# A decoder layer with 32 experts: input low parts on two engines, a table loaded first, and another order of work for the last expert

### Which function is being tuned?

```python
xn = rms_norm(x, norm_mix_g[l])
proj = xn @ w_in[l]                       # 1024 x 5120, split in r, k, v, q, k, v and two gates
...
x = x + h @ w_out[l]
xn = rms_norm(x, norm_ffn_g[l])
x = x + hier_moe(xn, w_grp[l], b_grp[l], w_exp[l], b_exp[l], w_gate[l], w_up[l], w_down[l])

# in hier_moe, for 32 experts of width 512, two of them chosen for each token:
h = jax.nn.silu(jnp.einsum('td,edh->teh', tc, w_gate)) * jnp.einsum('td,edh->teh', tc, w_up)
h = h * cc[..., None].astype(h.dtype)
return jnp.einsum('teh,ehd->td', h, w_down)
```

### What was edited?

GpSimd makes the first two pieces of the input's low parts and VectorE the last two, between its first and second weight split. ScalarE runs one square root on one element, a constant written by VectorE, ahead of the squares of the norm. The last load of the expert stream, the down rows of expert 31, is issued as two loads of 1 MB with a semaphore each, and TensorE waits for each half on its own. For the last expert TensorE does `weigh` and the combination of expert 30, and four matmuls whose result nobody reads, before the gate and up matmuls. The result is stored in two DMAs of 512 KB, one from each of two queues. Two semaphores are merged into another to make room.

```diff
@@ -414,10 +414,14 @@
             sp.wait_ge(s["half"], 2 * PRE)
             for idx in range(7, NR):
                 load(idx)
-            for idx in range(NR, 3 * NE):
+            for idx in range(NR, 3 * NE - 1):
                 last = idx - NR
                 sp.wait_ge(s["gu" if last % 3 < 2 else "dn"], last // 3 + 1)
                 load(idx)
+            idx = 3 * NE - 1
+            sp.wait_ge(s["gu" if (idx - NR) % 3 < 2 else "dn"], (idx - NR) // 3 + 1)
+            sp.dma_start(slot_of(idx)[:, 0:HALF], wd_v[NE - 1][:, 0:HALF]).then_inc(slot_in[ORDER[idx % NR]], 16)
+            sp.dma_start(slot_of(idx)[:, HALF:CHUNK], wd_v[NE - 1][:, HALF:CHUNK]).then_inc(pre_in[0], 16)
 
             n_over = over_count(sp)
             with sp.If(n_over > 0):
@@ -426,11 +430,9 @@
                     sp.wait_ge(s["dn"], NE + i)
                     for q in range(3):
                         moe_load(q, e, q)
-            for j in range(2):
-                cols = slice(256 * j, 256 * j + 256)
-                sp.wait_ge(s["fin"], j + 1)
-                sp.dma_start(out_v[:, :, cols], xrs[:, :, cols]).then_inc(s["out"], 16)
-            sp.wait_ge(s["out"], 64)
+            sp.wait_ge(s["fin"], 2)
+            sp.dma_start(out_v[:, :, 0:512], xrs[:, :, 0:512]).then_inc(s["out"], 16)
+            sp.wait_ge(s["out"], 32)
 
         @block.gpsimd
         def _(pool):
@@ -448,7 +450,7 @@
                 pool.dma_start(rows[row:row + CT, :], v.rearrange("a (n p) -> (a n) p", p=P)).then_inc(s["vecs2"], 16)
             pool.dma_start(R(O_G, 768, p1=32), bias_consts[0:32, 0:768]).then_inc(s["biasc"], 16)
             pool.dma_start(R(O_G + 768, 8, p1=32), rel_bias[:, :]).then_inc(s["biasc"], 16)
-            for q in range(4):
+            for q in range(2):
                 pool.wait_ge(s["xhi"], q + 1)
                 pool.tensor_tensor(xl[:, 2 * q:2 * q + 2], xnT[:, 2 * q:2 * q + 2, 1:T + 1], xh[:, 2 * q:2 * q + 2].bitcast(F32),
                                    ALU.subtract).then_inc(s["xlo"], 1)
@@ -490,6 +492,8 @@
             vec_in(mu_x[0].rearrange("a (n p) -> (a n) p", p=P), V_MX, 3 * KD)
             vec_in(r_k[0].rearrange("(n b) d -> n (b d)", b=2), V_RK, CT)
 
+            act.wait_ge(s["one"], 1)
+            act.activation(st_[0:1, 15:16], st_[0:1, 14:15], ACT.Sqrt)
             junk = R(O_V, D)
             for a in range(TT):
                 act.wait_ge(x_in[a], 16)
@@ -796,8 +800,8 @@
             for i in range(2):
                 cols = slice(512 + 256 * i, 768 + 256 * i)
                 act.activation(xrs[:, :, cols], acc[2 + i][:, :].rearrange("p (a n) -> p a n", a=TT), ACT.Copy).then_inc(s["fin_a"], 1)
-                act.wait_ge(s["fin_a"], i + 1)
-                act.dma_start(out_v[:, :, cols], xrs[:, :, cols]).then_inc(s["out"], 16)
+            act.wait_ge(s["fin_a"], 2)
+            act.dma_start(out_v[:, :, 512:1024], xrs[:, :, 512:1024]).then_inc(s["out"], 16)
 
         @block.vector
         def _(dve):
@@ -814,6 +818,7 @@
                 dve.wait_ge(s[name], count)
 
 
+            dve.memset(st_[0:1, 14:15], 1.0).then_inc(s["one"], 1)
             dve.memset(xnT[:, :, 0:1], 0.0)
             dve.wait_ge(s["rms0"], 3)
             link(dve.reciprocal(st_[:, 6:8], st_[:, 4:6]))
@@ -835,8 +840,12 @@
             for q in range(4):
                 x_scaled(q)
             pre_lo(dve, 0)
+            for q in (2, 3):
+                dve.wait_ge(s["xhi"], q + 1)
+                dve.tensor_tensor(xl[:, 2 * q:2 * q + 2], xnT[:, 2 * q:2 * q + 2, 1:T + 1], xh[:, 2 * q:2 * q + 2].bitcast(F32),
+                                  ALU.subtract).then_inc(s["xlo_d"], 1)
             pre_lo(dve, 1)
-            dve.wait_ge(s["vecT"], 1)
+            dve.wait_ge(s["gmixT"], 2)
             link(dve.tensor_copy(VT, banks[1][:, 0:NVEC]))
             dve.wait_ge(s["xnT"], KD)
             link(dve.tensor_tensor(xd_, xnT[:, :, 0:T], xnT[:, :, 1:T + 1], ALU.subtract))
@@ -848,7 +857,7 @@
                 ins.then_inc(s["xmix"], 1)
                 if i == 0:
                     pre_lo(dve, 2)
-                    dve.wait_ge(s["vecmm"], 1)
+                    dve.wait_ge(s["gmixT"], 3)
                     dve.tensor_tensor(TAB, banks[0][0:H, 0:NV], R(O_G + 384, NV, p1=H), ALU.add).then_inc(s["vec"], 1)
                     dve.wait_ge(s["bt"], 2)
                     dve.tensor_copy(BT.rearrange("p c n -> p (c n)"), banks[3][:, :]).then_inc(s["bt"], 1)
@@ -1407,7 +1416,7 @@
                 ins.then_inc(s["xT"], 1)
             pe.wait_ge(s["vecs"], 16 * 6)
             pe.wait_ge(s["vecs2"], 16 * 7)
-            pe.transpose(banks[1][:, 0:NVEC], R(O_K, P, p1=NVEC), ident[0:NVEC, 0:NVEC]).then_inc(s["vecT"], 1)
+            pe.transpose(banks[1][:, 0:NVEC], R(O_K, P, p1=NVEC), ident[0:NVEC, 0:NVEC]).then_inc(s["gmixT"], 1)
 
             def passes(bank_ap, stat, mov, first, last, fresh):
 
@@ -1426,7 +1435,7 @@
                 def part(w, v, ks, first=False, last=False):
                     for k in ks:
                         if v is xl:
-                            pe.wait_ge(s["xlo"], k // 2 + 1)
+                            pe.wait_ge(s["xlo" if k < 4 else "xlo_d"], k // 2 % 2 + 1)
                         elif w is h_:
                             pe.wait_ge(s["xhi"], k // 2 + 1)
                         for a in range(2):
@@ -1521,7 +1530,7 @@
                     pe.wait_ge(s["biasc"], 32)
                     pe.wait_ge(s["gmix"], 1)
                     pe.matmul(banks[0][0:H, 0:NV], R(O_G + 768, H, p1=32), R(O_G, NV, p1=32), start=True, stop=True)\
-                      .then_inc(s["vecmm"], 1)
+                      .then_inc(s["gmixT"], 1)
                     pe.wait_ge(s["bt"], 1)
                     for ct in range(CT):
                         for j in range(NQ):
@@ -1929,17 +1938,21 @@
                     ins = pe.transpose(gu_bank[b][:, 256 + 64 * k:256 + 64 * k + 64], v[:, :, k], ident[64:128, 64:128])
                 ins.then_inc(s["hTp"], 1)
 
+            def down_half(n, b, wd, h):
+                if h == 0:
+                    pe.wait_ge(s["hTs"], n + 1)
+                    pe.wait_ge(s["wTs"], n + 1)
+                w = wd.rearrange("p (h k n) -> p h k n", h=2, k=2)
+                for k in range(2):
+                    for j in range(4):
+                        ins = pe.matmul(y_bank[b][32 * j:32 * j + 32, 0:256], hTs[:, k, h, :],
+                                        w[:, h, k, 256 * j:256 * j + 256], start=(h == 0 and k == 0),
+                                        stop=(h == 1 and k == 1), skip_group_check=True)
+                return ins
+
             def down(n, b, wd):
-                pe.wait_ge(s["hTs"], n + 1)
-                pe.wait_ge(s["wTs"], n + 1)
-                w = wd.rearrange("p (h k n) -> p h k n", h=2, k=2)
-                for h in range(2):
-                    for k in range(2):
-                        for j in range(4):
-                            ins = pe.matmul(y_bank[b][32 * j:32 * j + 32, 0:256], hTs[:, k, h, :],
-                                            w[:, h, k, 256 * j:256 * j + 256], start=(h == 0 and k == 0),
-                                            stop=(h == 1 and k == 1), skip_group_check=True)
-                ins.then_inc(s["dn"], 1)
+                down_half(n, b, wd, 0)
+                down_half(n, b, wd, 1).then_inc(s["dn"], 1)
 
             def combine(n, b, first=False):
                 pe.wait_ge(s["ysb"], n + 1)
@@ -2014,9 +2027,20 @@
               .then_inc(s["foundT"], 1)
             step(7)
             pe.wait_ge(s["ovf"], 1)
-            for e in range(8, NE):
+            for e in range(8, NE - 1):
                 step(e)
-            combine(NE - 1, 1)
+            e = NE - 1
+            weigh(e)
+            combine(e - 1, 0)
+            for _ in range(4):
+                pe.matmul(gu_bank[0][:, 0:256], ident, xrs[:, 0, 0:256], start=True, stop=True)
+            enter(e)
+            turn_hidden(e, 1)
+            landed(pe, 3 * e + 2)
+            down_half(e, 1, slot_of(3 * e + 2), 0)
+            pe.wait_ge(pre_in[0], 16 * (PRE // 2 + 1))
+            down_half(e, 1, slot_of(3 * e + 2), 1).then_inc(s["dn"], 1)
+            combine(e, 1)
 
             n_over = over_count(pe)
             with pe.If(n_over > 0):
```

More of the change, by code:

```diff
@@ L98, in build @@
             "consts consts2 w_first gain vecs vecs2 lora_w lora2 biasc xre "
-            "rms0 xsn vecT gmixT gmix xT xnT xhi xlo xmix "
+            "rms0 xsn one gmixT gmix xT xnT xhi xlo xlo_d xmix "
             "hi lo_d half projev "
-            "vecmm vec vecst hank lora lt lact loraout "
+            "vec vecst hank lora lt lact loraout "
             "sq ssum qks qkn vtT vtok score nmx prob pnorm pT pTc av avc "
```

### Where does the old version spend its time?

The page is one execution under the profiler, slowest core; times in us unless marked ns, Lnnn a source line. Parts: engine busy times, 40 slices in busy tenths (PEclk is TensorE's granted clock), DMA queues, the critical chain, the costliest instruction groups (busy, mean ns, idle before and its releaser), DMA issues.

```text
span 746.9 us, 16065 instructions
## 1 busy us (share of the span) xinstructions
PE 602.9 (81%) x7342; PEld 456.2 (61%) x7342; DVE 260.9 (35%) x489; ACT 180.6 (24%) x306; POOL 44.1 (6%) x65
## 2 busy tenths in 40 slices
PE   4999998999999999998968767867667667557655
PEld 3879987888899999675534434544444444234323
DVE  4967967955367663424101000100010001000101
ACT  6347655333454445210000000000000000000000
POOL 5300000000003000000000000000000000000000
PEclk9999999999999999999988887898889889888988
DMA  9854530300864797999999999999999999999993
GB/s 314 265 186 159 200 114 3 115 3 4 331 233 159 238 353 315 371 430 427 425 428 426 427 426 429 424 428 427 426 428 427 426 427 426 427 426 428 425 423 114
DMA packets 34033, 240.23 MB, mean 322 GB/s; under 512 B 2812, under 2 KB 8156, under 8 KB 21676
## 3 DMA queue, kind: packets, MB, share of 16 engines
q1 hardware_dynamic: 29688, 233.10, 76.2%
q10 hardware_dynamic: 3300, 4.75, 2.0%
q0 software_dynamic: 976, 1.33, 0.7%
HBM read 238.11 MB, written 2.63 MB: 322 GB/s over the span
## 4 chain that ended last, share of the span: by engine, by line
PE 49%; DMA 38%; DVE 6%; issue 4%; POOL 1%; ACT 1%; SPq 0%; ACTq 0%; DVEq 0%
PE bank L1415 21%; DMA ring<-in_w_up_dram 16%; DMA ring<-in_w_gate_dram 12%; DMA slab<-in_w_up_dram 10%; PE bank L1914 10%; PE bank L1939 3%; PE bank L1906 2%; PE bank L1948 1%; POOL xs L453 1%; PE bank L1652 1%; DVE ring L1037 1%; PE bank L1496 1%; DMA reg<-in_consts_dram 1%; DVE wl L296 1%; PE bank L1929 1%
## 5 line engine op out<-in xcount | busy, mean ns | idle before, releaser
L1914 PE MATMUL bank<-ring,reg 128*32 128x256 f32 x1248 | 133.4, 491 | 62.8 <-issue 29.0
L1914 PEld LDWEIGHTS bank<-ring,reg 128*32 128x32 f32 x1248 | 66.2, 136 | 105.0 <-issue 89.8
L1415 PE MATMUL bank<-xs,wh 128*128 128x256 f32 x608 | 112.7, 288 | 0.0
L1302 DVE TENSOR_TENSOR slab<-bank,reg 64x256 f32<-64x256 f32 x32 | 13.7, 427 | 280.0 <-ACT reg L764 279.9
L1415 PEld LDWEIGHTS bank<-xs,wh 128*128 128x128 f32 x608 | 96.0, 194 | 1.9 <-issue 1.5
L1415 PE MATMUL bank<-xs,wl 128*128 128x256 f32 x304 | 86.5, 285 | 0.0
L1914 PE MATMUL bank<-slab,reg 128*32 128x256 f32 x576 | 61.4, 494 | 30.3 <-DMA slab<-in_w_up_dram 11.6
L764 ACT ACTIVATE reg<-bank 64x256 f32<-64x256 f32 x32 | 12.0, 376 | 293.2 <-PE bank L1914 293.2
L296 DVE TENSOR_TENSOR wl<-ring,wh 128x2048 fp32r<-128x2048 f32 x28 | 65.2, 2342 | 16.7 <-ACT wh L291 16.4
L1914 PEld LDWEIGHTS bank<-slab,reg 128*32 128x32 f32 x576 | 31.3, 137 | 51.5 <-issue 46.0
L1415 PEld LDWEIGHTS bank<-xs,wl 128*128 128x128 f32 x304 | 58.8, 194 | 0.0
(11 more groups left out here) (343 smaller groups left out, 859.1 us busy)
## 6 DMA issues: line engine op xcount, KB each, us to landing
ring<-in_w_up_dram SPq DMA_DIRECT2D x20, 2048.0 KB, 38.5
ring<-in_w_down_dram SPq DMA_DIRECT2D x20, 2048.0 KB, 42.6
ring<-in_w_gate_dram SPq DMA_DIRECT2D x19, 2048.0 KB, 43.4
ring<-in_w_in_dram SPq DMA_DIRECT2D x9, 2048.0 KB, 7.9
slab<-in_w_up_dram SPq DMA_DIRECT2D x9, 2048.0 KB, 38.0
slab<-in_w_down_dram SPq DMA_DIRECT2D x9, 2048.0 KB, 43.2
slab<-in_w_gate_dram SPq DMA_DIRECT2D x9, 2048.0 KB, 44.3
reg<-in_w_gate_dram SPq DMA_DIRECT2D x4, 2048.0 KB, 45.3
```

Of the source, the lines that this page charges most:

```text
L1302: dve.tensor_tensor(hb, gu_bank[b][64:128, 0:256], sg, ALU.mult).then_inc(s["h"], 1)
L1415: ins = pe.matmul(bank_ap, stat[a], mov[b], start=(first and i == 0 and fresh), stop=(last and i == 2), skip_group_check=True)
L1914: ins = pe.matmul(gu_bank[b][32 * j:32 * j + 32, 0:256], xt[k], w[:, k, j % 2], start=(k == 0), stop=(k == KD - 1), skip_group_check=True)
```

### How long did it take before?

| | us |
|---|---|
| median of the runs | 747.79 |
| the profiled execution, its own time | 748.71 |
| its span | 746.9 |
| TensorE matmul busy | 602.9 (81%) |
| VectorE busy | 260.9 (35%) |
| ScalarE busy | 180.6 (24%) |
| GpSimd busy | 44.1 (6%) |
| HBM read, mean over the span | 238.11 MB, 322 GB/s |

### What happened to the run time?

New time over old: 0.9939, so faster.

The kernel after takes 744.37 us (median of 5 runs, 743.48 to 745.28) against 747.79 us (747.62 to 749.87, 5 runs): 3.4 us or 0.46% less by the medians. The ratio on record is 0.9939, with a 95% interval of 0.9917 to 0.9961; it is not the quotient of these two medians, which is 0.9954 and lies within the interval.

| stretch | before, us | after, us | difference |
|---|---|---|---|
| start to the last expert's gate and up matmuls | 729.75 | 727.91 | -1.84 |
| these matmuls | 5.43 | 3.87 | -1.56 |
| their end to the start of the last combination | 4.71 | 4.25 | -0.46 |
| from there to the end of the span | 7.01 | 6.87 | -0.14 |

The account below looks back on a forecast made before the run. Bound by TensorE and its feeders up to about 366 us, then by the expert weight stream; 747.8 - 1.5 (head) - 1.1 - 0.4 (tail) = 744.8 us, likeliest 744.6 with the clock kept, range 743.2 to 746.8.

Parts of the forecast that it names:

- The fillers: Before the last expert's gate and up matmuls: older combination and four matmuls fill the gap; 1.6 us if clock full, counted 1.1.
- the terms of the sum: Whole kernel: 747.8 less 1.5 for the head, 1.1 for the matmuls' clock and 0.4 for the combination, 744.8 us.
- The combination moved ahead: Tail: taking the combination out from between the last expert's gate matmuls and the transposes saves 0.4 us.
- Down rows in two loads and one store an engine: Tail: split loads bring nothing, landing before hidden values are turned; fewer stores save one issue but lose overlap: zero.
- The stream passes the head on: Expert weight loads are released by semaphores of the head's TensorE work, so the stream starts earlier by the same amount.
- The sharing of the low parts: Head: TensorE ends the first group 1.58 us late for GpSimd; two subtractions done by VectorE are ready before their matmuls.
- The head's size: Head, sharing and early root table together: 1.5 us in all, with the expert stream starting earlier by the same amount.
- what the early root table does in the head: 1.28 us load leaves the norm's wait; ScalarE's first weight split then limits: 0.3 us gained; second GpSimd piece costs some tenths.
- The reading behind that step: Head of the kernel before: GpSimd's four subtractions end last, taking 8.70 us, 2.18 each.

### Why was the prediction right, and where it was not?

The forecast was 744.6 us in a range of 743.2 to 746.8; measured were 744.37 us, 3.4 us or 0.46% less than before by the medians (the ratio on record, 0.9939, says 0.61%, with an interval of 0.39% to 0.83%). The main cause of the outcome is in two parts of nearly equal size. At the end, filler matmuls keep TensorE's clock up through the wait for the last expert's weights, so that its gate and up matmuls take 3.87 us instead of 5.43. At the start, two of the input's four low parts no longer wait on GpSimd, and the last expert starts 1.84 us earlier in the profiled executions. The head's edits alone gave 0.9970 of the time before (0.9941 to 1.0000), the tail's alone 0.9978 (0.9950 to 1.0006).

- **The fillers (expected 1.6 us if the clock holds, counted at 1.1): right, 1.56 us.** With the four fillers alone taken out again TensorE idled 2.90 us, the clock fell to its lower level of 1.2 GHz on the way, and the matmuls took 5.50 us. With the 1.6 us in full the terms of the sum give 744.3 us, not the 744.6 that was called likeliest with the clock kept.
- **The combination moved ahead (expected 0.4 us): right, 0.46 us.** From the end of the gate and up matmuls to the start of the last combination it took 4.24 or 4.25 us in all six traces with the move, that without fillers included, and 4.71 in the two without it.
- **Down rows in two loads and one store an engine (expected nothing): right.** With both put back the stretch from the last gate and up matmuls to the end took 15.09 us instead of 14.99.
- **The stream passes the head on (expected one for one): right.** With the head's edits alone the last expert began 2.3 us earlier. From the end of the third group of projection matmuls to the last expert six of eight traces take 692.0 to 692.3 us, wherever the head ends.
- **The sharing of the low parts (the main term of the head's 1.5 us): right that it carries the head, and larger than thought.** With all four low parts on GpSimd again, and the root table still early, the kernel ran at 1.0031 (1.0017 to 1.0046) of before. GpSimd's four pieces took 10.76 us, TensorE waited 2.44 us for the last, and the clock fell afterwards. With the root table where it was, the sharing is the difference between 0.9978 (0.9950 to 1.0006) and 0.9951 (0.9927 to 0.9975), two intervals that overlap.
- **The head's size (expected 1.5 us): 1.84 us, partly by luck.** The first group ended 1.6 us earlier. Behind it the clock fell in the kernel before and not in the kernel after, for another 1.2 us, and a fall in the router's filler matmuls gave 0.9 us back. Nothing in the forecast accounted for either clock event; they happen to nearly cancel.
- **The step that failed: what the early root table does in the head.** It was to gain 0.3 us, and GpSimd's second piece was to hold TensorE back for some tenths. It held TensorE back for 1.68 us. The earlier root brings VectorE to its first weight split before GpSimd's second piece, and the two engines take turns: with the table load put back where it was, GpSimd's two pieces took 2.33 us instead of 4.37, and the stretch from ScalarE's first weight split to the end of the first group was 0.4 us shorter. What the early table gave, it gave elsewhere, in VectorE's chain of work: the third group started at 28.99 us, and at 29.59 with the later table. In all, the kernel with the later table ran at 0.9951 (0.9927 to 0.9975) of before, not to be told from 0.9939. Without the sharing the early table is a clear loss: 1.0031 (1.0017 to 1.0046) with it, 0.9978 (0.9950 to 1.0006) without, the tail's edits in both.

The reading behind that step was wrong as well. GpSimd's 8.70 us in the kernel before are not four pieces of 2.18 us each; they are two of about 1.2 and two of about 3.2, and the long ones are waits for VectorE. So the sharing does more than move half of the work: with the root table where it was it takes away both turns of waiting, with the early table one is left.

Left open: what makes the clock fall at one place in one run and not in another. The same instructions ran at 1.00 and at 0.50. And the head's 1.5 to 1.8 us is that of runs in which the first weights land by 11.2 us. In two profiled executions they landed by 12.0 and 12.2 us, the clock fell within the first group, and the third group ended at 37.7 and 38.0 us, against 37.8 before; how often that happens was not measured beyond eight profiles.

### What carries over to other kernels?

Read the duration of each instruction of a helper engine, not the mean: 1.2 and 3.2 us are an instruction and its wait for another engine, and moving work between GpSimd and VectorE then pays through the turns that it removes. An engine made ready earlier can run into another one: here the shortened chain made a neighbour's instruction 2 us longer, and no gain in the total time could be told. Ahead of the last short burst of matmuls behind a wait for a transfer, put old work and a few matmuls without a use into the gap, as the old work alone was not enough here; look at the granted clock of the burst to see whether there is something to win.

### What did the hardware show that was not expected?

- GpSimd's subtraction of 128x512 took 1.18 us alone and 3.22 us when a VectorE subtraction of 2048 elements (2.29 us) had begun first; VectorE's took 3.07 us when it was the one to wait.
- In the kernel after, the granted clock fell to 0.50 at 288 us, behind at least 3 us without a pause on TensorE, in code that ran at 1.00 in the kernel before; in another run it stood at 0.50 from 175 to 180 us. Ahead of the stream of expert weights these two falls and the one behind the first group in the kernel before cost 0.9, 2.9 and 1.5 us; falls near 352 us, within the stream, cost nothing visible. How much of the scatter between runs of one kernel comes from such falls was not measured.
- The first half chunk of weights (1 MB, issued at 2.6 us in every kernel) let ScalarE begin its first weight split at 10.40 to 12.17 us.
